# S5's first parameters on GpSimd, its other parameters among VectorE's low parts, the first loads reordered, HGRN2's masks beside the samples

## The edit

The order in which each engine tells of its results (`TOLD`) is adapted. S5's step size, its exponent and its turns are computed by GpSimd ahead of its constants; VectorE keeps the squares and the reciprocal, then waits for the turns. The sync engine's queue waits for the second piece of x before it issues the third, and nine small loads move from ScalarE's queue to it, behind chunks 5 to 8. TensorE waits for the identity later and takes the S5 sample products after chunk 12 and the first S5 input products after chunk 14. ScalarE negates `ct` later. The masks of HGRN2 are made in four parts between the samples' steps. What is computed stays the same.

```diff
@@ -169,7 +169,7 @@
-        ident_ready consts_ready mlp_ready ptt_zero cum_zero"""),
+        d_turns ident_ready consts_ready mlp_ready ptt_zero cum_zero"""),
@@ -480,7 +480,13 @@
             dst = w_in_ring[:, n % RING, 1, :].rearrange("p (k c) -> p k c", k=k)
             sp.dma_start(dst, src).then_inc(sem(f"raw{n % RING}"), 16)
+        def load(dst, src, name):
+            sp.dma_start(dst, src).then_inc(sem(name), 16)
+
         for q in range(8):
+            if q == 2:
+
+                sp.wait_ge(sem("x_loaded1"), 16)
             c = slice(2 * q, 2 * q + 2)
             sp.dma_start(x_t[:, c, :], A["x"][:, c, :]).then_inc(sem(f"x_loaded{q}"), 16)
             if q % 2 == 1:
@@ -518,6 +524,19 @@
         for n in range(FIRST + 4, END):
             load_chunk(n)
+            if n == FIRST + 4:
+                load(bn[:, :, :, :], A["s5_b"], "bn_loaded")
+                load(vecs[:, :, :], A["vecs"], "vecs_loaded")
+            if n == FIRST + 5:
+                load(ct[:, :, :, :], A["s5_c"], "ct_loaded")
+            if n == FIRST + 6:
+                load(h0[:, :, :, :], A["s5_h0"], "h0_loaded")
+                load(ws_t[:, :, :], A["gmlp_w_s"], "ws_loaded")
+                load(row[:, :], A["gmlp_row"], "row_loaded")
+            if n == FIRST + 7:
+                load(bf[:, :], A["fox_bf"], "bf_loaded")
+                load(pt[:, :], A["page_table"], "pt_loaded")
+                load(lnv[:, :, :], A["lnv"], "lnv_loaded")
             if n == C_STATES:
                 sp.dma_start(s_smp[:, :, :], A["state_hgrn"]).then_inc(sem("s_smp"), 16)
             if n == C_STATES_OUT:
@@ -563,6 +582,40 @@
     @block.gpsimd
     def _(pool):
         steps = Steps(pool, sem("pool_steps"), tell)
+
+
+        S = lambda n: s5p[:, n, :]
+        do, then = steps.do, steps.then
+
+        def exp_(dst, x, k, r):
+
+            then(pool.tensor_scalar(x, x, -87.0, 88.0, ALU.max, ALU.min))
+            then(pool.tensor_scalar(k, x, 1.0 / math.log(2.0), ROUND, ALU.mult, ALU.add))
+            then(pool.tensor_scalar(k, k, ROUND, None, ALU.subtract))
+            do(pool.tensor_scalar(r, k, -LN2_HIGH, None, ALU.mult))
+            then(pool.tensor_scalar(dst, k, -LN2_LOW, None, ALU.mult))
+            then(pool.tensor_tensor(r, r, x, ALU.add))
+            then(pool.tensor_tensor(r, r, dst, ALU.add))
+            then(pool.tensor_scalar(dst, r, 1.0 / 5040, 1.0 / 720, ALU.mult, ALU.add))
+            for c in (1.0 / 120, 1.0 / 24, 1.0 / 6, 0.5, 1.0, 1.0):
+                then(pool.tensor_tensor(dst, dst, r, ALU.mult))
+                then(pool.tensor_scalar(dst, dst, c, None, ALU.add))
+            then(pool.tensor_scalar(r.bitcast(I32), k, 127.0, 8388608.0, ALU.add, ALU.mult))
+            then(pool.tensor_tensor(dst, dst, r, ALU.mult))
+
+        pool.wait_ge(sem("s5_loaded"), 16)
+        exp_(S(9), S(2), S(10), S(11))
+        do(pool.tensor_tensor(S(8), S(0), S(9), ALU.mult))
+        then(pool.tensor_tensor(S(3), S(1), S(9), ALU.mult))
+        then(pool.tensor_scalar(S(11), S(3), 1.0 / (2 * math.pi), ROUND, ALU.mult, ALU.add))
+        then(pool.tensor_scalar(S(11), S(11), ROUND, None, ALU.subtract))
+        do(pool.tensor_scalar(S(13), S(11), -6.28125, None, ALU.mult))
+        then(pool.tensor_scalar(S(14), S(11), 6.28125 - 2 * math.pi, None, ALU.mult))
+        then(pool.tensor_tensor(S(3), S(3), S(13), ALU.add))
+        then(pool.tensor_tensor(S(3), S(3), S(14), ALU.add))
+        then(pool.tensor_scalar(S(3), S(3), 1.0 / (2 * math.pi), None, ALU.mult))
+        then(pool.tensor_scalar(S(3), S(3), 0.5, -0.5, ALU.min, ALU.max))
+        tell(pool, "d_turns", 1)
         steps.do(pool.memset(ident[:, :], 0.0))
         steps.do(pool.memset(bd[:, :, :, :, :], 0.0))
         steps.then(pool.memset(ones[:, :], 1.0))
@@ -762,13 +815,13 @@
                     v_unit(units[1])
                     units[1] += 1
+        until(9)
         pe.wait_ge(*told("ident_ready", 1))
-        until(9)
         pe.wait_ge(*told("s5_bd", 1))
         for r in range(2):
             transposes("s5_bt", r, [(P * q, bd[:, r, 4 * q:4 * q + 4, :, :].rearrange("p i g h -> p (i g h)"))
                                     for q in range(MT)])
-        until(13)
+        until(12)
         projected(pe, "su")
         pe.wait_ge(*told("s5_bt_ready", 1))
         bank = claim(pe, "s5_bus")[0]
@@ -778,6 +831,7 @@
                 col = (4 * r + i // 4) * DEC
                 ins = nc.tensor.matmul(PS[:, bank + i % 4, col:col + DEC], b, u[:, SEQ:TOK], start=True, stop=True)
         ins.then_inc(sem("made"), 1)
+        until(14)
         s5_bu(0)
         until(22)
         s5_bu(1)
@@ -1040,19 +1094,7 @@
         steps = Steps(act, sem("act_steps"), tell)
         A_ = nc.scalar.activation
-        def load(dst, src, name):
-            act.dma_start(dst, src).then_inc(sem(name), 16)
-
-        load(s5p[:, 0:3, :], A["s5"], "s5_loaded")
-        load(bn[:, :, :, :], A["s5_b"], "bn_loaded")
-        load(ct[:, :, :, :], A["s5_c"], "ct_loaded")
-        load(h0[:, :, :, :], A["s5_h0"], "h0_loaded")
-        load(vecs[:, :, :], A["vecs"], "vecs_loaded")
-        load(ws_t[:, :, :], A["gmlp_w_s"], "ws_loaded")
-        load(row[:, :], A["gmlp_row"], "row_loaded")
-        load(bf[:, :], A["fox_bf"], "bf_loaded")
-        load(pt[:, :], A["page_table"], "pt_loaded")
-        load(lnv[:, :, :], A["lnv"], "lnv_loaded")
+        act.dma_start(s5p[:, 0:3, :], A["s5"]).then_inc(sem("s5_loaded"), 16)
         def x_high(q):
             act.wait_ge(sem(f"x_loaded{q}"), 16)
@@ -1143,10 +1185,6 @@
-        act.wait_ge(sem("vecs_loaded"), 16)
-        act.wait_ge(sem("ct_loaded"), 16)
-        steps.then(A_(ct[:, 1, :, :], ct[:, 1, :, :], ACT.Copy, scale=-1.0))
-        tell(act, "s5_ct", 1)
         weights(6)
         act.wait_ge(*told("d_turns", 1))
         steps.do(A_(s5p[:, 9, :], s5p[:, 3, :], ACT.Sin, scale=PI_))
@@ -1162,6 +1200,11 @@
             steps.then(A_(er[:, b % 2, :, :], er[:, b % 2, :, :], ACT.Copy, scale=-2.0, bias=1.0))
             tell(act, "a_table", 1)
+        weights(10)
+        act.wait_ge(sem("vecs_loaded"), 16)
+        act.wait_ge(sem("ct_loaded"), 16)
+        steps.then(A_(ct[:, 1, :, :], ct[:, 1, :, :], ACT.Copy, scale=-1.0))
+        tell(act, "s5_ct", 1)
         weights(12)
         for r in range(2):
             copied("s5_bt", r, bt[:, r, :, :].rearrange("p q c -> p (q c)"), PS[:, 4 + r, :])
@@ -1571,25 +1614,14 @@
             then(V.scalar_tensor_tensor(dst, dst, 1.0, r, ALU.add, ALU.mult))
         dve.wait_ge(sem("s5_loaded"), 16)
-        exp_(S(9), S(2), S(10), S(11))
+        do(V.tensor_tensor(S(12), S(0), S(0), ALU.mult))
+        then(V.tensor_tensor(S(15), S(1), S(1), ALU.mult))
+        then(V.tensor_tensor(S(12), S(12), S(15), ALU.add))
+        then(V.reciprocal(S(12), S(12)))
         more()
-        do(V.tensor_tensor(S(8), S(0), S(9), ALU.mult))
-        then(V.tensor_tensor(S(3), S(1), S(9), ALU.mult))
-
-        then(V.tensor_scalar(S(11), S(3), 1.0 / (2 * math.pi), ROUND, ALU.mult, ALU.add))
-        then(V.tensor_scalar(S(11), S(11), ROUND, None, ALU.subtract))
-        then(V.scalar_tensor_tensor(S(3), S(11), -6.28125, S(3), ALU.mult, ALU.add))
-        then(V.scalar_tensor_tensor(S(3), S(11), 6.28125 - 2 * math.pi, S(3), ALU.mult, ALU.add))
-        then(V.tensor_scalar(S(3), S(3), 1.0 / (2 * math.pi), None, ALU.mult))
-        do(V.tensor_scalar(S(3), S(3), 0.5, -0.5, ALU.min, ALU.max))
-        steps.settle()
-        tell(dve, "d_turns", 1)
+        dve.wait_ge(*told("d_turns", 1))
         exp_(S(2), S(8), S(13), S(14))
         more()
-        do(V.tensor_tensor(S(12), S(0), S(0), ALU.mult))
-        then(V.tensor_tensor(S(13), S(1), S(1), ALU.mult))
-        then(V.tensor_tensor(S(12), S(12), S(13), ALU.add))
-        do(V.reciprocal(S(12), S(12)))
         dve.wait_ge(*told("a_sin", 1))
         then(V.tensor_tensor(S(9), S(9), S(9), ALU.mult))
         then(V.tensor_scalar(S(9), S(9), -2.0, 1.0, ALU.mult, ALU.add))
@@ -1651,17 +1683,6 @@
         s5_angle(1)
         more()
-        t_s, s_s = level_mask[:, 0, :], level_mask[:, 1, :]
-        then(V.tensor_tensor(level_mask[:, 2, :], t_s, s_s, ALU.bitwise_xor))
-        then(V.tensor_tensor(level_mask[:, 3, :], t_s, s_s, ALU.is_gt))
-        then(V.tensor_tensor(level_mask[:, NL, :], level_mask[:, 2, :], level_mask[:, 3, :], ALU.mult))
-        for n, b in enumerate(HGRN_LEVELS):
-            do(V.tensor_scalar(level_mask[:, n, :], level_mask[:, NL, :], b, None, ALU.is_ge))
-        steps.settle()
-        more()
-        for n in range(NL - 1, 0, -1):
-            then(V.tensor_tensor(level_mask[:, n, :], level_mask[:, n, :], level_mask[:, n - 1, :], ALU.subtract))
-        do(V.tensor_copy(level_mask[:, NL, :], ident[:, :]))
         do(V.tensor_copy(pick[:, 0:DEC], ident[0:32 + DEC, 0:DEC]))
         steps.settle()
         do(V.tensor_tensor(pick[:, 0:DEC], pick[:, 0:DEC], ident[0:32 + DEC, 32:32 + DEC], ALU.add))
```

(27 more changed lines are left out.)

## The computation

```python
z = x @ W['w_in'][l]
fq, fk, fv, ff, su, hq, hf, hi, hg, gu, gv, gt = split_cols(z)
...
# s5_mixer: parameters
dt = jnp.exp(log_dt)[:, None]
mag = jnp.exp(lr * dt)
ab_re, ab_im = mag * jnp.cos(li * dt), mag * jnp.sin(li * dt)
den = lr * lr + li * li
nr, ni = ab_re - 1.0, ab_im
coef_re = (nr * lr + ni * li) / den
coef_im = (ni * lr - nr * li) / den
bb_re = coef_re[..., None] * br - coef_im[..., None] * bi
bb_im = coef_re[..., None] * bi + coef_im[..., None] * br
...
# hgrn2_mixer: causal decay within a chunk
decay = jnp.exp(jnp.where(mask[:, :, None], diff, -jnp.inf))
att = jnp.einsum('bhtd,bhtsd,bhsd->bhts', qt, decay, kt)
```

## Where the time went without the edit

| what | before |
|---|---|
| median of three runs | 1766.19 us |
| the profiled execution's own time | 1767.19 us |
| its span in the trace | 1765.1 us |
| TensorE (PE) busy | 1714.8 us, 97% |
| VectorE (DVE) busy | 1038.2 us, 59% |
| ScalarE (ACT) busy | 791.7 us, 45% |
| GpSimd (POOL) busy | 23.6 us, 1% |
| VectorE's instruction that ends S5's turns (L1584) | starts at 26.08 us |
| first transposes of `bd` on TensorE (L664) | 45.25 us |
| the S5 sample products on TensorE (L779) | 59.54 to 61.48 us |

### Profiler output for the unedited kernel

How to read it: one execution, slowest core, us unless ns; L and a number is a source line. 1 busy time by engine, 2 the same in 40 slices (tenths; PEclk the granted TensorE clock), 3 DMA queues, 4 the chain that set the end, 5 groups by cost and what they waited for, 6 DMA issues and landing times.

```text
span 1765.1 us, 33323 instructions
## 1 busy us (share of the span) xinstructions
PE 1714.8 (97%) x13826; PEld 1661.1 (94%) x13826; DVE 1038.2 (59%) x1240; ACT 791.7 (45%) x878; POOL 23.6 (1%) x47
## 2 busy tenths in 40 slices
PE   6999999999999999999997999999999999999995
PEld 6999989899999999999997999999999999999995
DVE  7877788666657545455577444444444444454655
ACT  4455544466544444444345444434344443333433
POOL 1000000000010000000000000000000000000000
PEclk9999999999999999999998999999999999999998
DMA  7565567876757887666554555555555555555552
GB/s 223 145 194 164 155 187 233 247 215 208 221 152 238 275 252 235 188 180 180 179 171 128 163 177 180 179 178 178 179 179 178 178 179 182 180 180 179 180 178 75
DMA packets 309117, 329.63 MB, mean 187 GB/s; under 512 B 12175, under 2 KB 289939, under 8 KB 308756
## 3 DMA queue, kind: packets, MB, share of 16 engines
q1 hardware_dynamic: 306736, 325.36, 59.8%
q10 hardware_dynamic: 2276, 2.76, 0.4%
HBM read 322.31 MB, written 5.77 MB: 186 GB/s over the span
## 4 chain that ended last, share of the span: by engine, by line
PE 93%; DVE 4%; ACT 1%; DMA 1%; issue 1%; SPq 0%; ACTq 0%; DVEq 0%
PE ps L648 15%; PE ps L1007 15%; PE ps L1006 14%; PE ps L1008 14%; PE ps L649 14%; PE ps L650 14%; PE ps L738 1%; PE ps L718 1%; PE ps L876 1%; DVE w_split L1441 1%; DMA w_in_ring<-in_w_in 1%; PE ps L686 0%; PE ps L697 0%; DMA w_in_ring<-in_w_out 0%; PE ps L664 0%
## 5 line engine op out<-in xcount | busy, mean ns | idle before, releaser
L2122 DVE TENSOR_TENSOR w_lo<-w_raw,w_hi 128x1024 fp32r<-128x1024 f32 x264 | 323.0, 1225 | 366.1 <-ACT w_hi L1355 364.6
L648 PE MATMUL ps<-xh,w_split 128*128 128x264 f32 x1680 | 486.9, 290 | 16.4 <-DVE w_split L1441 16.3
L1441 DVE TENSOR_TENSOR w_split<-w_in_ring,w_split 128x1024 fp32r<-128x1024 f32 x276 | 338.0, 1228 | 261.9 <-ACT w_split L1067 253.2
L1355 ACT ACTIVATE w_hi<-w_raw 128x1024 fp32r<-128x1024 f32 x264 | 279.7, 1061 | 454.3 <-PE ps L1008 449.5
L649 PE MATMUL ps<-xl,w_split 128*128 128x264 f32 x1680 | 479.7, 286 | 0.0
L650 PE MATMUL ps<-xh,w_split 128*128 128x264 f32 x1680 | 479.1, 285 | 0.0
L1067 ACT ACTIVATE w_split<-w_in_ring 128x1024 fp32r<-128x1024 f32 x276 | 290.8, 1059 | 358.5 <-DMA w_in_ring<-in_w_in 265.2
L1006 PE MATMUL ps<-xh,w_hi 128*128 128x264 f32 x1408 | 403.5, 287 | 11.4 <-DVE xl L2173 11.4
L1007 PE MATMUL ps<-xl,w_hi 128*128 128x264 f32 x1408 | 404.1, 287 | 0.0
L1008 PE MATMUL ps<-xh,w_lo 128*128 128x264 f32 x1408 | 403.2, 286 | 0.0
L648 PEld LDWEIGHTS ps<-xh,w_split 128*128 128x128 f32 x1680 | 319.0, 190 | 39.9 <-issue 29.5
(11 more groups left out here) (422 smaller groups left out, 1614.5 us busy)
## 6 DMA issues: line engine op xcount, KB each, us to landing
w_in_ring<-in_w_in SPq DMA_DIRECT2D x210, 512.0 KB, 3.7
w_raw<-in_w_ffn_up SPq DMA_DIRECT2D x176, 512.0 KB, 3.6
w_raw<-in_w_ffn_down SPq DMA_DIRECT2D x88, 512.0 KB, 3.3
kv<-in_cache_k SPq DMA_DIRECT2D x64, 258.0 KB, 3.8
w_in_ring<-in_w_branch SPq DMA_DIRECT2D x32, 512.0 KB, 3.4
kv<-in_cache_v SPq DMA_DIRECT2D x64, 256.0 KB, 3.8
w_in_ring<-in_w_out SPq DMA_DIRECT2D x32, 512.0 KB, 3.3
x_t<-in_x SPq DMA_DIRECT2D x8, 264.0 KB, 8.3
```

Of the source, the lines that this page charges most:

```text
L648: nc.tensor.matmul(out, w_split[:, slot, 0, c], right_h[:, k, :], start=first, stop=False)
L1355: A_(w_hi[:, n % RING2, :], raw[:, n % RING2, :], ACT.Copy).then_inc(sem("hi2"), 1)
L1441: V.tensor_tensor(w_split[:, slot, 1, :], w_in_ring[:, slot, 1, :], w_split[:, slot, 0, :], ALU.subtract).then_inc(sem("lo_done"), 1)
L2122: V.tensor_tensor(w_lo[:, n % RING2, :], raw[:, n % RING2, :], w_hi[:, n % RING2, :], ALU.subtract).then_inc(sem("lo2"), 1)
```

## Measured

New time over old: 0.9969, so close to no change.

The changed kernel took 1760.5 us, the median of nine runs (1759.21 to 1761.35), against 1765.95 us before (nine runs, 1763.94 to 1766.56). The ratio is 0.9969 with a 95% interval of 0.996 to 0.9978, so it is faster by 0.31%, or 5.45 us.

What follows compares the result with a forecast made beforehand. The prediction took TensorE as the bound, still starving for low parts. Gains of 2.5 (start), 1.5 (VectorE's chain), 0.5 (chunk placement) and 0.3 us (clock) sum to 4.8 us, giving 1761.4 us, range 1756.0 to 1766.5.

Steps and rivals of the forecast that it cites:

- The first matmul comes 2.5 us earlier: At the start: with x's first two pieces and one chunk alone in flight, TensorE's first matmul comes an estimated 2.5 us earlier.
- This gain should reach the end: After the start: all that follows is released by data, so the 2.5 us from the earlier first matmul should reach the end.
- GpSimd's steps take 13 us and end near 17 us: GpSimd's S5 work: about 30 dependent steps of 0.43 us need some 13 us, ending near 17 us.
- the strongest rival: GpSimd's small steps take twice as long or stall; turns end near 31 us, time about 1771 us; chance of slower 0.11.
- VectorE's chain gets shorter, and 1.5 us of the later gaps come back: VectorE's S5 chain loses some 22 steps, about 4.5 us; 1.5 us of TensorE's 6.5 us of later gaps come back.
- Chunks between the sample products and the input products save a wait of half a microsecond: On TensorE: placing chunks between the S5 sample products and S5 inputs saves a wait, counted as 0.5 us.
- The low clock may shift or shrink: Around the S5 sample products: two stretches at clock 0.73 and 0.51 lose about 3.4 us; 0.3 us counted as gain.
- The masks are worth almost nothing: The masks, 1.04 us for one part, stood where the next wait was ScalarE's table; worth almost nothing.

## Review

### Why the prediction came close, and which of its steps failed

The prediction was 1761.4 us and the measured time is 1760.5 us, but the gain did not come as the terms of its sum had it. The main cause of the outcome is S5's first exponent and turns on GpSimd, which takes them out of the chain of VectorE's small steps that TensorE's next chunks wait for: with these alone back on VectorE the kernel took 1764.31 us, so they carry 3.8 us of the 5.45 us by the times, and 3.0 us by the traces up to TensorE's transposes of `bd`. The second is TensorE's order around the S5 sample products, which keeps the clock at 2.4 GHz: that order alone, in the kernel before, brought 2.4 us, and putting it back cost 2.1 us. The effects overlap and do not add up exactly.

- The first matmul comes 2.5 us earlier: right. It came at 9.12 us against 11.47 us.
- This gain should reach the end, as all that follows is released by data: this step failed. TensorE waits for VectorE's low parts from chunk 6 on, and what sets these is VectorE's chain, not the first matmul. That chain began only 1.23 us earlier (the low part of chunk 4 started at 18.31 us instead of 19.54 us). With the loads put back the first matmul came 3.2 us later, but the transposes that the chain leads to came only 1.2 us later, and the time rose by 0.24 us. With the loads reordered and the S5 steps on VectorE the first matmul came at 8.33 us and the transposes at 45.09 us, where they were before: one part of the gain was gone when the chain began, the rest was lost beside GpSimd's work, of which more below.
- GpSimd's steps take 13 us and end near 17 us: undersized. They ran from 3.98 to 20.24 us, 16.3 us. Undisturbed, a step starts about 0.3 us after the last; beside a low part of VectorE single steps took 1.1 to 1.2 us. The turns were in time by 1.2 us: the strongest rival, in which they come late and both other engines stand still, was closer than its chance suggested.
- VectorE's chain gets shorter, and 1.5 us of the later gaps come back: the mechanism was right, the term mis-sized. The low part of chunk 7 started at 30.02 us instead of 33.06 us, and that is what moved the transposes by 3.01 us: 1.23 us of it is the chain's earlier start, 1.81 us its shortening from 13.52 to 11.71 us between the low parts of chunks 4 and 7. In the waits it hardly shows (6.5 us became 6.2 us), since TensorE also asks earlier: the sum of waits was the wrong place to look for the worth of a shorter chain.
- What took back part of it was not foreseen: GpSimd's work on the spatial mixer's operands moved from 11 us to 25 us, into VectorE's chain, where single steps grew from 0.17 to 1.28 us. With that work held back the kernel took 1759.0 us, 1.5 us less. Either part of the change, the reordered loads or GpSimd's S5 steps, is enough to move it: with the loads put back it stood behind GpSimd's S5 steps and began at 23.25 us, and with the S5 steps on VectorE it waited for its load and began at 24.19 us. The Trainium skill, "GPSIMD Engine Reference", section Specifications, says that GpSimd's SBUF interfaces are "Shared with VectorE (contention with DVE instructions in a 2-port perf mode or with two SBUF inputs)". The trace agrees for two inputs: the steps that grew most, 0.17 us to 1.28 us and to 1.13 us, read two tiles. Steps with one input grew to 0.5 and 0.6 us, and one to 1.03 us beside a GpSimd memset of 0.95 us; whether these ran in a 2-port mode no trace shows.
- Chunks between the sample products and the input products save a wait of half a microsecond: right, the 0.55 us is gone.
- The low clock may shift or shrink, counted as 0.3 us: mis-sized. Together with the half microsecond of the wait, TensorE's order was counted at 0.8 us, and it measured 2.1 and 2.4 us in the two runs on it (1.99 and 3.77 us in their traces). The clock did not fall at all. That TensorE's order decides it is shown both ways: with the new order alone the clock stayed at 1.00 there and the second S5 input products came 3.06 us earlier, and with the old order put back it fell again to 0.5.
- The masks are worth almost nothing: nothing in the traces speaks against it. They now fill waits of VectorE of about 1 us each near 200 us, and the group of matmuls beside them keeps its spacing of 3.53 us. They were not moved by themselves.

So the total was near by luck: one term was too large (the earlier start, 2.5 us for at most 1.2 us) and two were too small (VectorE's chain, 1.5 us for 3.0 to 3.8 us, and TensorE's order), and these errors cancelled.

What stays open: the trace puts the S5 steps at 3.0 us up to the transposes while the times say 3.8 us, and the loads at 1.2 us while the times say 0.24 us. Executions of one kernel differ by 1.2 to 4.4 us, and the work around the first layer norm alone, from the first sums to the first feed-forward matmul, took 9.92 us in the profile before and 11.42 us in that with the S5 steps on VectorE, where the granted clock was 0.66 and then 0.50 in the first 4 us of it, against 1.00 before. What the reordered loads would bring without the collision beside GpSimd's work was not run.

### What to carry to other kernels

Find which engine's chain is late at the point where the bottleneck starves, and change that chain; an earlier start in front of it counts only by as much as that chain begins earlier. When loads or the steps of an idle engine are reordered, follow what moves with them, what the loads release and what stands behind the new steps: work that comes to lie beside a chain of small steps can slow some of them several times over, as 0.17 us became 1.28 us here. Between two groups of small matmuls that wait on another engine, put full-size work that is ready, and look at the granted clock before and after.

### What the runs showed of the hardware that was not expected

A clock drop can cost nothing. With the S5 steps on VectorE, TensorE waited 4.26 us for chunk 6's low part and then ran at half clock (its windows: us, busy time and instructions of PE, PEld, DVE, ACT and POOL, granted clock, DMA share, GB/s):

```profile
28.00:31.00 3.00, 0.41 (x2) 0.41 (x3) 2.69 (x12) 1.85 (x3) 0.00 (x0) 0.81 0.46 156
31.00:36.50 5.50, 5.50 (x27) 5.50 (x27) 5.16 (x21) 0.55 (x2) 0.00 (x0) 0.50 0.00 0
```

Yet the transposes came at 45.09 us, as in the kernel before, which kept clock 1.00 there: VectorE was the slower engine (the low part of chunk 7 started at 33.05 us, and at 33.06 us before), and the slower matmuls only filled the wait. With the drop at 61.6 us in the kernel before it was otherwise: TensorE's old order, which brings that drop and a wait of 0.55 us, cost 2.0 and 3.8 us in the traces of the two runs on it, because TensorE set the pace by then.

GpSimd and VectorE slow each other in both directions. GpSimd's steps on 128x16 elements took 0.20 to 0.27 us alone, and in the profile after 1.11, 1.18, 1.10 and 1.21 us where VectorE wrote the low parts of chunks 1 to 4:

```profile
7.59 0.26 POOL L602 TENSOR_SCALAR s5p<-s5p 128x16 f32<-128x16 f32 x1
7.75 1.23 DVE L1484 TENSOR_TENSOR w_split<-w_in_ring,w_split 128x1024 fp32r<-128x1024 f32 x1 [1.89 <-ACT w_split L1109]
7.94 1.11 POOL L601 TENSOR_TENSOR s5p<-s5p 128x16 f32<-128x16 f32 x1
...
12.57 1.23 DVE L1484 TENSOR_TENSOR w_split<-w_in_ring,w_split 128x1024 fp32r<-128x1024 f32 x1 [2.02 <-ACT w_split L1109]
12.68 1.18 POOL L603 TENSOR_SCALAR s5p<-s5p 128x16 int32<-128x16 f32 x1
```

There it was the short GpSimd step that waited out VectorE's long one; near 27 us it was the other way round.
